# ScalarE's scaling and x one-hots of the first matrix build moved ahead of the query copy

## The edit

The items of a place are put in another order. Before, a query (or pick step) came first, and behind it the x and y one-hots of the place's new quads ("make"), and the scaling, the matmuls and the copies of the quads of the place before. Now the scaling of the earlier quads and the x one-hots of the new ones ("makex", ScalarE alone) stand ahead of the query; behind it stand the y one-hots ("makey", VectorE alone), the matmuls and the copies. Where the earlier and the new quads together exceed the three slots for one-hots, the rest of the new ones is made at the end of the place. The orders of TensorE and VectorE stay what they were; ScalarE's query copy and spill now come behind the scaling and the x one-hots.

```diff
@@ plan()
     for i, it in enumerate(out):
+        if i in places:
+            upto = QUADS * (places.index(i) + 1) // len(places)
+            step = [("quad", 0, q) for q in range(built, upto)]
+            pending = steps[-1] if steps else []
+            free = max(0, XQ - len(pending))
+            mixed += [("scale",) + q[1:] for q in pending]
+            mixed += [("makex",) + q[1:] for q in step[:free]]
+            mixed.append(it)
+            mixed += [("makey",) + q[1:] for q in step[:free]]
+            mixed += pending
+            mixed += [("take",) + q[1:] for q in pending]
+            for q in step[free:]:
+                mixed += [("makex",) + q[1:], ("makey",) + q[1:]]
+            built = upto
+            steps.append(step)
+            continue
         mixed.append(it)
         if i == begin:
             mixed += [("split", 0), ("turnpicks", 0)]
-        if i in places:
-            upto = QUADS * (places.index(i) + 1) // len(places)
-            steps.append([("quad", 0, q) for q in range(built, upto)])
-            built = upto
-            n = len(steps) - 1
-            mixed += [("make",) + q[1:] for q in steps[n]]
-            mixed += [("scale",) + q[1:] for q in steps[n - LAG]] if n >= LAG else []
-            mixed += steps[n - LAG] if n >= LAG else []
-            mixed += [("take",) + q[1:] for q in steps[n - LAG]] if n >= LAG else []
-    for step in steps[-LAG:]:
+    for step in steps[-1:]:
         mixed += [(kind,) + q[1:] for kind in ("scale", "quad", "take") for q in step]
@@ ScalarE
-                elif kind == "make":
+                elif kind == "makex":
                     x_quad(("quad",) + it[1:])
@@ VectorE
-                elif kind == "make" or (kind == "quad" and it[1]):
+                elif kind == "makey" or (kind == "quad" and it[1]):
                     make_quad(("quad",) + it[1:])
```

More of the change, by code:

```diff
@@ L40 @@
 XQ = 3
-LAG = 1
 LAG_FROM = 1
```

## The program it belongs to

```python
qh = (xb @ peer_wq).reshape(n, PEER_HEADS, 2, PEER_HALF)        # 8 heads, 2 halves of 128
s = jnp.einsum('thcd,ckd->thck', qh, peer_keys)                  # 128 scores of each half
sv, si = lax.top_k(s, 16)
cand = sv[:, :, 0, :, None] + sv[:, :, 1, None, :]
cidx = si[:, :, 0, :, None] * 128 + si[:, :, 1, None, :]
top_s, pos = lax.top_k(cand.reshape(n, 8, 256), 16)
eidx = jnp.take_along_axis(cidx.reshape(n, 8, 256), pos, axis=-1)
g = jax.nn.softmax(top_s, axis=-1)
u = jnp.take(peer_u, eidx, axis=0)                               # 128 rows of 1024 a token
coef = g * gelu(jnp.einsum('thkd,td->thk', u, xb))
out = jnp.einsum('thk,thkd->td', coef, jnp.take(peer_v, eidx, axis=0))
```

## Baseline

| | |
|---|---|
| time, median of 3 runs | 2289.74 us (2285.05 to 2290.74) |
| profiled execution | 2292.47 us, span 2290.7 us |
| TensorE busy | 1815.9 us (79%) |
| VectorE busy | 1586.2 us (69%) |
| GpSimd busy | 963.1 us (42%) |
| ScalarE busy | 458.3 us (20%) |
| mean granted TensorE clock | 0.866 of full speed |
| transfers | 628.03 MB, mean 274 GB/s |

### Profiler output for the unedited kernel

How to read it: one execution, slowest core, us unless ns; L and a number is a source line. 1 busy time by engine, 2 the same in 40 slices (tenths; PEclk the granted TensorE clock), 3 DMA queues, 4 the chain that set the end, 5 groups by cost and what they waited for, 6 DMA issues and landing times.

```text
span 2290.7 us, 18609 instructions
## 1 busy us (share of the span) xinstructions
PE 1815.9 (79%) x5999; PEld 1257.8 (55%) x5999; DVE 1586.2 (69%) x3419; ACT 458.3 (20%) x1089; POOL 963.1 (42%) x787
## 2 busy tenths in 40 slices
PE   5969872978778686646235999999985699999999
PEld 2445730446657344434234666666664566666666
DVE  0562879965776754455888997787859976666665
ACT  1231010122222214454435000000026610000000
POOL 0000035733544552322565566555543264454442
PEclk9968985967776898777567999999998899999999
DMA  4503457996866594533576999999993489999998
GB/s 154 184 0 132 144 182 254 349 304 185 263 214 219 181 381 158 177 128 116 165 264 229 395 392 409 409 409 409 401 374 120 138 335 409 409 410 409 409 409 334
DMA packets 234729, 628.03 MB, mean 274 GB/s; under 512 B 62911, under 2 KB 75475, under 8 KB 234624
## 3 DMA queue, kind: packets, MB, share of 16 engines
q0 software_dynamic: 110592, 402.70, 47.4%
q1 hardware_dynamic: 118248, 216.79, 25.9%
q10 hardware_dynamic: 5792, 7.34, 0.9%
HBM read 613.85 MB, written 13.14 MB: 274 GB/s over the span
## 4 chain that ended last, share of the span: by engine, by line
PE 49%; DVE 9%; ACT 4%; POOL 2%; issue 1%; DMA 1%; ACTq 0%; SPq 0%; PEldq 0%; DVEq 0%
PE ps L1288 39%; PE ps L1234 4%; PE ps L1274 3%; DVE rows L1990 3%; PE ps L1214 2%; POOL rows L980 2%; ACT arena L1630 1%; ACT arena L1618 1%; DVE arena L2021 1%; DVE arena L2027 1%; DVE arena L2040 1%; ACT arena L1621 1%; DVE h_rows L2021 1%; PE ps L1247 1%; DVE arena L2025 0%
## 5 line engine op out<-in xcount | busy, mean ns | idle before, releaser
L980 POOL DMA_INDIRECT rows<-in_peer_u_dram,idx x640 | 829.6, 1296 | 1143.7 <-DVE dots L1990 688.2
L1288 PE MATMUL ps<-arena 128*128 128x512 f32 x2048 | 883.2, 594 | 10.3 <-DMA arena<-in_peer_v_dram 7.7
L1990 DVE CUSTOM_DVE_ANT_0 rows<-rows,h_rows 128x1024 f32<-128x1024 f32 x640 | 760.6, 1222 | 179.8 <-DMA rows<-in_peer_u_dram,idx 175.1
L1288 PEld LDWEIGHTS ps<-arena 128*128 128x128 f32 x2048 | 605.0, 295 | 287.5 <-issue 12.5
L1274 PE MATMUL ps<-arena 128*128 128x128 f32 x768 | 146.3, 355 | 174.9 <-ACT arena L1630 168.7
L1274 PEld LDWEIGHTS ps<-arena 128*128 128x128 f32 x768 | 129.8, 257 | 189.3 <-issue 184.7
L2040 DVE SCALAR_TENSOR_TENSOR arena<-rows,dots,arena 128x1024 f32<-128x1024 f32 x128 | 164.4, 1285 | 85.9 <-DMA rows<-in_peer_v_dram,idx 85.1
L980 POOL DMA_INDIRECT rows<-in_peer_v_dram,idx x128 | 129.4, 1011 | 156.2 <-DVE arena L2040 136.9
L1044 PE MATMUL ps<-arena 128*128 128x512 f32 x400 | 180.6, 611 | 13.8 <-DVE gates L1974 12.5
L1234 PE MATMUL ps<-arena 128*128 128x256 f32 (+1 forms) x512 | 159.8, 470 | 2.3 <-ACT arena L1516 2.3
L1044 PEld LDWEIGHTS ps<-arena 128*128 128x128 f32 x400 | 77.7, 197 | 108.0 <-issue 93.5
(11 more groups left out here) (191 smaller groups left out, 1485.8 us busy)
## 6 DMA issues: line engine op xcount, KB each, us to landing
arena<-in_peer_v_dram SPq DMA_DIRECT2D x256, 512.0 KB, 6.8
arena<-in_w_in_dram SPq DMA_DIRECT2D x10, 2048.0 KB, 10.1
arena<-in_peer_wq_dram SPq DMA_DIRECT2D x8, 2048.0 KB, 10.5
rows<-in_peer_u_dram,idx POOLq DMA_INDIRECT x640, 9.0
arena<-in_w_out_dram SPq DMA_DIRECT2D x4, 2048.0 KB, 9.5
arena<-in_cache_k_dram SPq DMA_DIRECT2D x64, 128.0 KB, 6.9
arena<-in_cache_v_dram SPq DMA_DIRECT2D x32, 256.0 KB, 5.2
arena<-in_x_prompt_dram SPq DMA_DIRECT2D x8, 512.0 KB, 6.6
```

The source lines that it names most:

```text
L980: nc.gpsimd.indirect_dma_start(rows[:, (row + k) % SLOTS, :], None, table[0], bass.IndirectOffsetOnAxis(ap=idx[:, n * GRP + k:n * GRP + k ...
L1288: ins = pe.matmul(bank(2 * s + half), coefs[:, s, :, i], vring[:, n % VRING, 512 * half:512 * (half + 1)], start=(i == 0), stop=False, ski ...
L1990: v.tensor_tensor_reduce(rows[:, r % SLOTS, :], rows[:, r % SLOTS, :], h_rows[:, e % 2, :], 1.0, 0.0, ALU.mult, ALU.add, dots[:, n * GRP + ...
```

## Timing with the edit

The kernel took 2199.97 us, median of 4 runs (2195.24 to 2202.42); the kernel before took 2290.24 us beside it.

What follows compares the result with a forecast made beforehand. TensorE was taken to set the pace among the second pass's queries, its matrix matmuls waiting for ScalarE. Of 82.7 us of waits about 15 come back, leaving about 67 us of gain: 2223 us, between 2205 and 2246 us.

Steps and rivals of the forecast that it cites:

- What bounds the stretch: Queries 2 to 15 of the second pass, 858 to 1083 us: TensorE sets the pace, 82.7 us idle ending with ScalarE's scaling.
- A query, put at some 16 us: Second pass: a query takes some 16 us, TensorE and ScalarE working in strict alternation before the matrix matmuls.
- What returns: Second-pass queries: of the 82.7 us of TensorE's waits for scaling, about 15 come back, leaving a gain of about 67 us.
- The reason given for what comes back: Later rounds of the second pass: VectorE becomes the limit of some, and ScalarE's share sometimes overruns the query matmuls; about 15 us.
- the sum: Second-pass queries: no work is removed, TensorE is busy 136 of 225 us, and only waits shrink, by about 67 us.
- The pick steps behind the queries: From 1083 to 1117 us VectorE is busy 30.8 of 34 us, so nothing is gained there.
- What lies behind shifts as a whole: Gathers and the matrix work behind them start when the last pick is done, and should shift as a whole.
- The other way out: Second-pass queries: ScalarE, waiting for y one-hots, delays copy, scores and top-16, about 2 us in each of 14; 2318 us, slower 0.03.

## Review

### Why the prediction put the gain too low

The main cause of the 90 us: ScalarE's scaling of the first build's y one-hots no longer stands between a query's scores and the matrix matmuls (those that form the 128x128 coefficient matrices, four a quad). TensorE's idle time among the queries of the second pass fell from 88.6 to 19.8 us, and, idling less, TensorE got a granted clock of 0.94 of full speed instead of 0.78, which made the same matmuls 24.3 us shorter. That is 93.1 us of the query stretch; the kernel went from 2290.24 to 2199.97 us, where 2223 us had been forecast, in a range of 2205 to 2246 us.

- **What bounds the stretch: right.** The forecast had TensorE's matrix matmuls wait for ScalarE in a strict alternation. With the scaling alone moved ahead, and the x one-hots left behind the query copy, the kernel took 2204.63 us; its ratio to before, 0.9617 (0.9591 to 0.9643), overlaps with that of the whole change, 0.9605 (0.9581 to 0.963). With the x one-hots alone moved ahead it took 2249.46 us, because TensorE then still waited 2.27 us for spill (the copy of the scores) and scaling behind the scores of each query, and 28.5 us in sum at five pick steps. So the scaling's place is what counts, and the x one-hots hurt by standing ahead of it. A query, put at some 16 us, took 12.9 to 16.1 us without a pick step in it and 20.2 to 24.3 us with one.

- **What returns: nearly right, in part by luck.** Of the 82.7 us that TensorE waited for the scaling, 15 were expected to come back, which left a gain of 67. It now waits 19.6 us for it, so 63.1 us went. Another wait of 5.9 us, for VectorE's y one-hots, on which the sum had not counted, went as well, and the idle time fell by 68.8 us. The reason given for what comes back holds: the chain of waits of the later rounds runs through VectorE's row products and pick steps, and 15.7 us of the scaling's own start is a wait for VectorE's y one-hots.

- **The step that failed: the sum held TensorE's matmuls at their old length.** It took the 136 us that TensorE was busy in a stretch of 225 us as fixed, since no work was removed, and counted waits alone. With the change the same matmuls took 113.1 us instead of 137.4: the term put at nothing is worth 24.3 us. They had been long because TensorE idled. Behind a gap of 4.25 us, eight matrix matmuls of the kernel before took 2.04 us and the query behind them 7.25 us, where the first two queries of the same stretch, ahead of its first wait for scaling, took 5.33 us each. That the gaps made it, and not something else that the change brought, is shown by a kernel with ScalarE's old order and unread matmuls in the gaps behind the scores: ScalarE's waits ended as late as before, eight matrix matmuls took 1.13 us and a query 5.33 us, the granted clock of the stretch was 0.91, the stretch was 14.8 us shorter, and the kernel 17.5 us faster than before (ratio 0.993, 0.9902 to 0.9957). The gaps at the pick steps were left unfilled there, so the 24.3 us as a whole are not reproduced by it.

- **On the clock, the Trainium skill agrees.** The Trainium skill, page "TensorE: Matmul & The Clock Gate", section "What's actually happening", says that "the default state is throttled, and activity releases the throttle", with 1.2 and 2.4 GHz as the two levels. The trace agrees: 2.04 us for eight matmuls beside 1.06 to 1.13 us is nearly the factor of two between them, and the granted clock over the first eight queries of the kernel after, run without a gap, is 1.00 (below). The same page of the Trainium skill, section "HAM oscillation — how this bites in real kernels", tells of a kernel in which each tile's wait for a transfer throttles the clock anew. Here the waits were for ScalarE, behind queries and pick steps, 17 of them with 82.7 us in sum.

The kernel after, in stretches (length, busy PE, PEld, DVE, ACT, POOL; granted clock, DMA share, GB/s):

```profile
857.80:910.90 53.10, 53.10 (x236) 36.15 (x236) 39.07 (x105) 40.15 (x110) 26.97 (x20) 1.00 0.74 271
910.90:954.00 43.10, 31.18 (x145) 22.57 (x143) 37.50 (x102) 30.86 (x86) 22.16 (x16) 0.88 0.71 232
954.00:990.00 36.00, 28.11 (x125) 19.84 (x124) 31.74 (x77) 28.23 (x79) 16.47 (x12) 0.91 0.59 188
990.00:1026.40 36.40, 12.71 (x54) 11.19 (x54) 35.71 (x88) 24.94 (x70) 11.46 (x8) 0.54 0.42 138
```

In the first, TensorE is busy all of the time and the clock is full. In the second and third the pick steps come in, VectorE is busy 87 and 88% of the time, and TensorE waits again. In the last one VectorE is busy 98% and sets the pace.

- **The pick steps behind the queries: right in kind.** No gain was expected there, as VectorE was busy 30.8 of 34 us; they took 35.7 instead of 32.9 us, 2.8 us more.

- **What lies behind shifts as a whole: right for the dense work**, which took 1032.5 and 1032.7 us. The gathers and the second build ahead of it took 141.0 and 134.4 us; in three other variants of the kernel they took 134.3 to 137.0 us, so this part of the difference between the traces is not put down to the change.

- **The other way out, ScalarE held back by VectorE's y one-hots ahead of the query copy, 2 us more in each of 14 queries, 2318 us:** such waits exist, ten of them with 15.7 us in sum, but TensorE waited only 0.3 us for a query copy, and the stretch became 93.1 us shorter.

### What to carry to other kernels

Where two engines hand work to and fro, look for the piece that the waiting engine needs and whose inputs are ready a round earlier, and put it ahead of the hand-over; work that merely stood before it in the queue need not move with it, so long as it comes behind. When TensorE's idle time goes, price its busy time anew as well: take the length of the same matmuls from a stretch of the same trace with a full granted clock, and count the difference as a part of the gain, at most: here parts of the stretch stayed at 0.88 and 0.91. Then look at which engine becomes the limit, since the idle time that stays is set by it.

### What the runs showed of the hardware

Matmuls whose results nobody reads made a kernel faster: with 154 of them in TensorE's gaps it was 17.5 us of 2293 faster, and the query stretch 14.8 us shorter, although TensorE was busy 33.8 us longer in it (171.1 instead of 137.4 us).

The length of one gap does not settle how fast the matmuls behind it run. The first line is from the kernel with the x one-hots alone moved ahead, the other two are from the kernel after (start, us, what, and in brackets the gap):

```profile
893.61 3.60 PE L1280 MATMUL ps<-arena 128*128 128x128 f32 x16 [2.27 <-ACT arena L1636]
957.80 1.13 PE L1280 MATMUL ps<-arena 128*128 128x128 f32 x8 [3.62 <-ACT arena L1636]
1001.97 2.05 PE L1280 MATMUL ps<-arena 128*128 128x128 f32 x8 [1.99 <-ACT arena L1636]
```

Behind gaps of 2.27 us, groups of eight took 1.13 us in the first of these kernels, but this group of sixteen took 3.60 us, at a granted clock of 0.53, where sixteen took 2.30 us in the kernel whose gaps were filled. In the kernel after, eight took 1.13 us behind a gap of 3.62 us, and 2.05 us behind one of 1.99 us at the pick steps behind the queries, a stretch in which TensorE was busy 12.7 of 36.4 us. In the kernel before, eight took 1.51 to 2.04 us behind gaps of 4.25 us.
